# A fused encoder layer on eight cores: constants moved behind the band's units, and folded rows loaded over all 128 partitions

## What was changed

The bias table and its parts are loaded behind the first halves of x and of the weights, which come in two pieces and no longer in four. The bias, the sinks and `valid` are issued behind unit 23, where the bias stood behind unit 9 and the others behind unit 16. The rotary tables and the gains of the queries and keys move from behind units 11 and 12 to behind units 16 to 18; `h` moves from behind unit 13 to behind unit 30, and `p` with the later gains from behind unit 18 to behind unit 31. The folded rows come in one DMA over 128 partitions and not in two over 64, the bias in four DMAs over 128 partitions and not in two over 64. The mean square of the own tokens is no longer computed from `h`: it is taken from `x_ms` with two small matmuls. The rest of the diff lowers the numbers that are waited for.

```diff
             def load_folded(dst, src, done):
-                for s in range(2):
-                    sp.dma_start(dst[rows(s), :], src[:, s * FOLD:(s + 1) * FOLD]).then_inc(consts_in[done], 16)
+                sp.dma_start(dst, src.rearrange("t (s c) -> s t c", s=2)).then_inc(consts_in[done], 16)
...
                 sp.wait_ge(bias_out, 16)
-                for s in range(2):
-                    skewed = bass.AP(tensor=bias_scratch.tensor, offset=s * PITCH + REL0 - OWN0 - (TOK - 1),
-                                     ap=[[1, TOK], [2 * PITCH, HEADS // 2], [1, BAND]])
-                    sp.dma_start(bias[rows(s), :, :], skewed).then_inc(bias_in, 16)
+                for n in range(HEADS // 2):
+                    skewed = bass.AP(tensor=bias_scratch.tensor, offset=2 * n * PITCH + REL0 - OWN0 - (TOK - 1),
+                                     ap=[[PITCH, 2], [1, TOK], [1, BAND]])
+                    sp.dma_start(bias[:, n, :], skewed).then_inc(bias_in, 16)
...
-            for k in range(CB):
-                part = slice(k * P, (k + 1) * P)
-                sp.dma_start(raw[:, 0, :].rearrange("p (t c) -> p t c", t=TT)[:, :, part], x_v[:, :, part]).then_inc(first_x_in[k], 16)
-                sp.dma_start(raw_of(0)[:, cols(k)], weights[0, :, cols(k)]).then_inc(first_w_in[k], 16)
-                if k == 1:
-                    load_bias_parts()
+            for n in range(2):
+                part, half = slice(n * 2 * P, (n + 1) * 2 * P), slice(n * FOLD, (n + 1) * FOLD)
+                sp.dma_start(raw[:, 0, :].rearrange("p (t c) -> p t c", t=TT)[:, :, part], x_v[:, :, part]).then_inc(first_x_in[n], 16)
+                sp.dma_start(raw_of(0)[:, half], weights[0, :, half]).then_inc(first_w_in[n], 16)
             load_x(1)
+            load_bias_parts()
...
-                if u == 9:
-                    load_bias()
-                if u == 11:
+                if u == 16:
                     sp.dma_start(cos[:, :, :], c_cos.rearrange("(t p) c -> p t c", p=P)).then_inc(consts_in["rope"], 16)
+                if u == 17:
                     sp.dma_start(sin[:, :, :], c_sin.rearrange("(t p) c -> p t c", p=P)).then_inc(consts_in["rope"], 16)
-                if u == 12:
+                if u == 18:
                     sp.dma_start(qk_gain[:, 0, :], q_norm_g.to_broadcast([P, HD])).then_inc(consts_in["qk_g"], 16)
                     sp.dma_start(qk_gain[:, 1, :], k_norm_g.to_broadcast([P, HD])).then_inc(consts_in["qk_g"], 16)
-                if u == 13:
-                    load_folded(h, x[OWN0:OWN0 + TOK, :], "h")
-                if u == 16:
+                if u == U_OUT - 1:
+                    load_bias()
                     sp.dma_start(sinks[:, :], sink_logits.to_broadcast([P, HEADS])).then_inc(consts_in["sinks"], 16)
                     sp.dma_start(valid[:, :], c_valid.to_broadcast([P, BAND])).then_inc(consts_in["valid"], 16)
-                if u == 18:
+                if u == U_OUT + 6:
+                    load_folded(h[:, :], x[OWN0:OWN0 + TOK, :], "h")
+                if u == U_OUT + 7:
                     sp.dma_start(p_tok[:, :], p).then_inc(consts_in["p"], 16)
...
                 if k == KT - 1:
                     pe.wait_ge(xt_done, KT)
-                    norm_sum(N_X, 1)
...
                         unit(q_unit(n), B_Q, xt[:, n, OWN0:OWN0 + TOK], n == 0, n == KT - 1)
+                        if n == KT - 3:
+
+                            pe.wait_ge(x_mean, 1)
+                            for s in range(2):
+                                last = pe.matmul(bank[rows(s), B_NORM, 0:1], ident[:, 0:TOK], x_ms[:, OWN0 // P:OWN0 // P + 1],
+                                                 start=True, stop=True)
+                            last.then_inc(norm_mm, 1)
...
-                if k == KT - 3:
-                    act.wait_ge(consts_in["h"], 32)
-                    act.activation(junk[:, :], h[:, :], ACT.Square, accum_out=sumsq[:, N_X, 0:1]).then_inc(h_squared, 1)
...
-            folded_mean(N_X)
+            dve.wait_ge(norm_mm, N_X + 1)
+            dve.tensor_copy(ms[:, N_X:N_X + 1], bank[:, B_NORM, 0:1]).then_inc(norm_mean, 1)
```

More of the change, by code:

```diff
@@ L226, in build @@
         slot_in = [sem(f"slot_in{s}") for s in range(SLOTS)]
-        first_x_in, first_w_in = ([sem(f"first_{a}_in{b}") for b in range(CB)] for a in "xw")
+        first_x_in, first_w_in = ([sem(f"first_{a}_in{b}") for b in range(2)] for a in "xw")
         last_in = [sem(f"last_in{b}") for b in range(CB)]
@@ L348, in _ @@
                 if u == late:
-                    load_folded(gate, ple_norm_g.to_broadcast([TOK, D]), "ple_g")
-                    load_folded(final_gain, final_norm_g.unsqueeze(0).to_broadcast([TOK, D]), "final_g")
+                    load_folded(gate[:, :], ple_norm_g.to_broadcast([TOK, D]), "ple_g")
+                    load_folded(final_gain[:, :], final_norm_g.unsqueeze(0).to_broadcast([TOK, D]), "final_g")
             sp.wait_ge(*used(BEFORE[UNITS - 1][1]))
@@ L388, in _ @@
             pool.wait_ge(sink_ready, 2)
-            pool.wait_ge(bias_in, 32)
+            pool.wait_ge(bias_in, 16 * HEADS // 2)
             pool.wait_ge(consts_in["valid"], 16)
@@ L410, in _ @@
             pool.wait_ge(h_added, 6)
-            pool.wait_ge(consts_in["final_g"], 32)
+            pool.wait_ge(consts_in["final_g"], 16)
             pool.tensor_tensor(y[:, COLS:FOLD], h[:, COLS:FOLD], final_gain[:, COLS:FOLD], ALU.mult).then_inc(f_gained, 1)
@@ L425, in transpose_x @@
                 if k < CB:
-                    pe.wait_ge(first_x_in[k], 16)
+                    pe.wait_ge(first_x_in[k // 2], 16)
                 elif k % CB == 0:
@@ L610, in _ @@
                         pe.wait_ge(p_ready, 1)
-                        norm_sum(N_MLP, 2)
+                        norm_sum(N_MLP, 1)
                 if c == 0:
@@ L626, in _ @@
                     if c == 0 and k == FB:
-                        norm_sum(N_PLE, 3)
+                        norm_sum(N_PLE, 2)
             transpose_h(2)
@@ L634, in _ @@
                 if k == FB // 2:
-                    norm_sum(N_GATE, 4)
+                    norm_sum(N_GATE, 3)
             for b in (0, 2, 1, 3):
@@ L640, in _ @@
                     last.then_inc(gate_mm, 1)
-            norm_sum(N_FINAL, 6)
+            norm_sum(N_FINAL, 5)
         @block.scalar
@@ L654, in halves_of @@
                 if u == 0:
-                    act.wait_ge(first_w_in[s], 16)
+                    act.wait_ge(first_w_in[s // 2], 16)
                 elif s % GROUPS == 0:
@@ L1000, in add_to_h @@
                 dve.wait_ge(*used(unit_))
-                dve.wait_ge(consts_in["h"], 32)
+                dve.wait_ge(consts_in["h"], 16)
                 for half in range(2):
@@ L1025, in _ @@
                     dve.wait_ge(norm_ready, N_PLE + 1)
-                    dve.wait_ge(consts_in["ple_g"], 32)
+                    dve.wait_ge(consts_in["ple_g"], 16)
                     for half in range(2):
@@ L1038, in _ @@
             folded_mean(N_FINAL)
-            dve.wait_ge(consts_in["final_g"], 32)
+            dve.wait_ge(consts_in["final_g"], 16)
             dve.wait_ge(norm_ready, N_FINAL + 1)
```

## The computation

```python
u = rmsnorm(h, attn_norm_g)
proj = u @ w_in                      # q, k, v of head groups A and B
oa = global_axial_attention(...)     # per-head norms of q and k, rotary
ob = window_sink_attention(...)      # |i-j| <= 128, relative bias, sink logit
h = h + concat([oa, ob]) @ w_out
m = rmsnorm(h, mlp_norm_g)
h = h + square(relu(m @ w_up)) @ w_down
e = rmsnorm(p @ ple_w, ple_norm_g)
h = h + sigmoid(rmsnorm(h, gate_norm_g) @ w_gate) * e
return rmsnorm(h, final_norm_g)
```

## Where the time went without the edit

| | before |
|---|---|
| median of 3 runs | 641.79 us (640.47 to 643.65) |
| profiled execution, its own time | 643.08 us |
| its span on the slowest core | 641.3 us (cores 629.7 to 641.3) |
| TensorE matmul busy | 487.0 us, 76% |
| VectorE, ScalarE, GpSimd busy | 96.4, 86.9, 17.4 us |
| read from HBM | 202.68 MB, 317 GB/s over the span |
| chain that ended last | DMA 58%, TensorE 21% |

### Profiler output for the unedited kernel

How to read it: one execution, slowest core, us unless ns; L and a number is a source line. 1 busy time by engine, 2 the same in 40 slices (tenths; PEclk the granted TensorE clock), 3 DMA queues, 4 the chain that set the end, 5 groups by cost and what they waited for, 6 DMA issues and landing times.

```text
span 641.3 us, 4911 instructions; the slowest of 8 cores (629.7 to 641.3 us)
## 1 busy us (share of the span) xinstructions
PE 487.0 (76%) x2018; PEld 197.2 (31%) x2018; DVE 96.4 (15%) x176; ACT 86.9 (14%) x208; POOL 17.4 (3%) x23
## 2 busy tenths in 40 slices
PE   8999979799999999866667666666666667666763
PEld 4464555588343333211112111112111112112111
DVE  4242256663401000000000000000000000001002
ACT  3241335472310002000000000001000001001002
POOL 0000222100000000000000000000000000000001
PEclk9998898889888889899999999999999999999897
DMA  7999999974899999999999999999999999999981
GB/s 171 344 331 288 268 358 343 340 272 190 250 331 323 342 339 349 346 348 332 338 346 345 344 346 326 345 342 347 346 336 333 344 347 349 346 323 343 343 300 39
DMA packets 35126, 203.55 MB, mean 317 GB/s; under 512 B 4144, under 2 KB 8304, under 8 KB 11552
## 3 DMA queue, kind: packets, MB, share of 16 engines
q1 hardware_dynamic: 34944, 202.98, 93.8%
q10 hardware_dynamic: 160, 0.26, 0.1%
HBM read 202.68 MB, written 0.54 MB: 317 GB/s over the span
## 4 chain that ended last, share of the span: by engine, by line
DMA 58%; PE 21%; DVE 1%; ACT 1%; issue 0%; POOL 0%; SPq 0%; POOLq 0%; DVEq 0%; ACTq 0%
DMA raw<-in_weights 37%; PE bank L421 13%; DMA raw_late<-in_weights 11%; DMA raw_last<-in_weights 10%; PE bank L443 1%; PE bank L446 1%; PE bank L449 1%; PE bank L542 1%; PE bank L523 1%; PE bank L531 1%; PE bank L500 0%; SPq L289 0%; PE bank L533 0%; ACT junk L692 0%; POOL q_rstd L406 0%
## 5 line engine op out<-in xcount | busy, mean ns | idle before, releaser
L421 PE MATMUL bank<-raw,act_b 128*64 128x512 f32 x416 | 105.0, 632 | 36.6 <-DMA raw<-in_weights 35.7
L421 PE MATMUL bank<-raw,act_a 128*64 128x512 f32 x368 | 91.0, 623 | 36.9 <-DMA raw<-in_weights 36.6
L421 PE MATMUL bank<-raw_late,act_a 128*64 128x512 f32 x200 | 50.6, 630 | 24.7 <-DMA raw_late<-in_weights 24.4
L421 PEld LDWEIGHTS bank<-raw,act_b 128*64 128x64 f32 x416 | 28.0, 141 | 104.5 <-issue 62.2
L421 PE MATMUL bank<-raw_late,act_b 128*64 128x512 f32 x176 | 43.1, 615 | 16.8 <-DMA raw_late<-in_weights 16.8
L421 PEld LDWEIGHTS bank<-raw,act_a 128*64 128x64 f32 x368 | 24.2, 140 | 102.0 <-DMA raw<-in_weights 63.6
L1020 DVE TENSOR_SCALAR y<-bank,rstd 128x512 f32<-128x512 f32 x4 | 3.0, 750 | 289.3 <-PE bank L421 289.3
L792 ACT ACTIVATE y<-bank,rstd 128x512 f32<-128x512 f32 x4 | 2.8, 688 | 313.8 <-PE bank L421 313.8
L443 PE MATMUL bank<-w_hi,x_hi 128*128 128x512 f32 x112 | 35.8, 438 | 5.5 <-ACT w_hi L658 5.5
L421 PE MATMUL bank<-raw,xt 128*64 128x512 f32 x128 | 34.4, 688 | 3.8 <-DMA raw<-in_weights 3.8
L446 PE MATMUL bank<-w_lo,x_hi 128*128 128x512 f32 x112 | 32.7, 410 | 0.8 <-DVE w_lo L834 0.8
(11 more groups left out here) (137 smaller groups left out, 258.5 us busy)
## 6 DMA issues: line engine op xcount, KB each, us to landing
raw<-in_weights SPq DMA_DIRECT2D x122, 1024.0 KB, 32.8
raw_late<-in_weights SPq DMA_DIRECT2D x48, 1024.0 KB, 33.3
raw_last<-in_weights SPq DMA_DIRECT2D x14, 1024.0 KB, 33.2
raw<-in_x SPq DMA_DIRECT2D x3, 1024.0 KB, 15.2
raw<-in_weights SPq DMA_DIRECT2D x8, 256.0 KB, 14.9
raw<-in_x SPq DMA_DIRECT2D x4, 256.0 KB, 5.6
bias<-bias_scratch SPq DMA_DIRECT2D x2, 384.0 KB, 9.2
h<-in_x SPq DMA_DIRECT2D x2, 256.0 KB, 13.4
```

The costliest lines, as they stand in the source:

```text
L421: last = pe.matmul(bank[rows(b // 2), banks[b % 2], :], act, raw_of(u)[:, cols(b)], start=start, stop=stop)
```

## Timing with the edit

Change in run time: +6.9%.

The changed kernel takes 685.37 us (684.23 to 687.43, 4 runs), the kernel before 641.13 us beside it: the ratio is 1.069, with a 95% interval of 1.0637 to 1.0742. It is slower by 44 us; 649 had been forecast. In some executions the cores of one die are granted a lower clock and take longer: ratios and intervals leave such runs out, the medians do not.

What follows compares the result with a forecast made beforehand. The weight stream was taken to bound the kernel only in part, its late slots waiting for TensorE in the band. 641.8 + 11.5 (late band) - 4 (given back) = 649 us, range 642.5 to 655 us.

Steps and rivals of the forecast that it cites:

- The direction: Whole kernel: slower than the kernel before, chance 0.78; within 0.5% had 0.12 and faster 0.10.
- The fuller transfers of the two gains save perhaps 1 us: Loads of the two gains: their new transfers fill better and give back perhaps 1 us.
- those of the bias and of `h` no longer slow the stream: Loads of bias and `h`: no longer badly filled, so `valid` lands near 106 us instead of about 108.7.
- `valid` behind unit 23 delays `x_rstd`, since GpSimd works in order: GpSimd before the band: `valid` lands later and is added before `x_rstd`, which starts near 110 us instead of 98.4.
- 11.5: Start of the band: TensorE begins near 118 us instead of 106.3, about 11.5 us late, and the slots with it.
- the 108.7 of the count of bytes: Landing of `valid`: 6.8 MB more ahead of it at 343 GB/s are 19.9 us, so about 108.7 us.
- the 106 that the prediction went by: Landing of `valid`: near 106 us when badly filled transfers of bias and `h` no longer slow the stream.
- The way to the other side: Landing of `valid`: before about 95 us, small transfers overtaking queued weights, giving 639 us; chance of faster 0.10.
- The first stage 3 us sooner: First stage, without `h` and bias (1.3 MB): TensorE could finish its first 16 steps perhaps 3 us sooner.
- 7.9 us from `x_rstd` to the first band matmul: Before the band: keys and values must leave their banks first, taking 7.9 us, so TensorE starts near 118 us.
- About 3 us given back by the clock of a rested TensorE: Band of 55 us: TensorE rests before it and may be granted more than 0.88, giving back about 3 us.

## Looking back

### Why the prediction was wrong

The direction was right, and so was one of the two causes. The main one was missed, and the time was 36 us over the forecast.

**The main cause: the new form of the bias, of `h` and of the two gains.** One DMA for both partition halves has a source with an outermost dimension of 2, and it runs on two of the 16 DMA engines. In the changed kernel the share falls to 0.13 or 0.14 of 16 engines, 45 to 55 GB/s, behind the bias and behind `h`, and SyncE is held 25.45 us in the issue of four bias DMAs, so that nothing reaches the other fourteen. With only the forms put back (two DMAs per transfer, one for each partition half) the ratio to the kernel before falls from 1.069 to 1.0237, 29 us of the 44; with only the forms put into the kernel before it takes 682.77 us against 642.78. That it is the outermost dimension, and not the reading of the bias by heads, was shown by the bias in eight DMAs of 64 rows: the same rows in the same order by head were issued in 8.23 us, and the kernel took 667.65 us. The Trainium skill ("DMA: Bandwidth & Descriptors", section "Why a DMA increments its semaphore by 16 and not by 1") states that a DMA runs on the largest number of engines, up to 16, that divides the slowest dimension that isn't 1 of both sides; these are 128 partitions and 2 here, and so two engines. The trace agrees with its 0.13.

**"The fuller transfers of the two gains save perhaps 1 us", and those of the bias and of `h` no longer slow the stream.** This is the step that failed. The prediction took 128 partitions in a DMA for a sign that it fills the engines, gave it a saving, and had no row for the new form. With the gains queued, the share of the transfers fell to 0.15 in the changed kernel (the last number but one of this stretch from 236 to 240 us). In the kernel before it stayed at 0.97 to 1.06 from 205 to 230 us, behind its gains.

```profile
236.00:240.00 4.00, 3.75 (x17) 1.36 (x17) 1.29 (x2) 0.98 (x2) 0.00 (x0) 0.81 0.15 57
```

With the bias put right and `h` and the gains left as changed, 12 us remained above the kernel with all forms put back, and TensorE waited 13.9 us for a unit queued behind the gains.

**`valid` behind unit 23 delays `x_rstd`, since GpSimd works in order.** This holds, and it would not have saved the forecast: with the forms put back alone the kernel took 657.77 us, still over the 655 of its range. There `x_rstd` started at 114.07 us, where the prediction said 110 and the kernel before had 98.42. With GpSimd's order changed as well, the addition behind the inverse roots, it started at 89.69 us, and the ratio fell from 1.0237 to 0.990. So the wait costs 22 us, where the prediction had 11.5. Two terms were mis-sized. GpSimd could go on at about 110.2 us, when the sinks, issued just ahead of `valid`, had landed; that is 1.5 us after the 108.7 of the count of bytes and 4 after the 106 that the prediction went by. And the prediction measured only against the old start of `x_rstd`, not against the one that the faster first stage would have allowed. The way to the other side, small transfers that overtake the queued weights and land before 95 us, did not show: the sinks are 4 KB and took 30.3 us from issue to landing.

**The first stage 3 us sooner.** `x_ms` was written at 90.4 us and not at 98.1, nearly 8 us sooner. The stretch from 25 to 75 us goes with it: TensorE was busy for all 50 us, before for 45.9, and from 50 to 75 us the stream moved 329 GB/s and not 278. The gain was real but not reached, as `x_rstd` waited for the bias.

**7.9 us from `x_rstd` to the first band matmul, for the banks to be emptied.** The rows were misread here. In the kernel before TensorE was busy with the queries until the band began:

```profile
98.62 7.77 PE L421 MATMUL bank<-raw,xt 128*64 128x512 f32 x32
106.31 1.07 PE L443 MATMUL bank<-w_hi,x_hi 128*128 128x512 f32 x3
```

With the forms put back the step took 6.1 us, 114.07 to 120.16, with TensorE idle. So the band began 13.9 us late, not 15.7.

**About 3 us given back by the clock of a rested TensorE.** This was luck where it seems to fit. With the forms put back the last slots of the band were released at 173.71 us against 160.79 before, 12.9 us late where `x_rstd` was 15.7 late. Of these 2.8 us, 1.8 are the step above; the band itself took 53.6 us and not 54.5, 0.9 us less, at a granted clock of 1.00 (2.4 GHz) from 150 us on. Nor is the rest shown as the cause of that clock: with GpSimd's order changed as well TensorE waited only 3.1 us ahead of the band, the clock was also 1.00 from 125 us on, and the band took 53.8 us. The end came 15 us late; where the other 2 us arose is open.

**The sum.** In shares of the ratio: the whole change with the old forms and GpSimd freed (its addition behind the inverse roots) -0.010 (interval -0.014 to -0.006), the wait on GpSimd +0.034, the forms +0.045, which makes 1.069. The shares depend on the order, for the two causes overlap. With GpSimd freed first, the forms cost 0.062 (0.990 against 1.052) and the wait the 0.017 that are left; the forms are the larger in either order. Of the forms, the bias alone costs 0.019 above the kernel with all forms put back, and `h` and the gains 0.018; these two sum to 24 of the 29 us, and the other 5 are within what the intervals leave open. How `h` and the gains share theirs was not tried. With GpSimd's order alone changed, the kernel still took 679.42 us, and TensorE waited 30.9 us for a unit behind the gains.

### What to carry to other kernels

Before two DMAs are merged into one, look at the outermost dimension of both sides of what comes out. In a profile, a share of the DMA engines that sinks to a plain fraction such as 2/16, while the issuing engine sits in a DMA instruction for many microseconds, is the sign of a transfer on few engines. When a constant is moved later, follow the in-order engine that consumes it, and ask what stands behind that wait; here an addition whose result the kernel before first used at 167 us held a root that could be taken at 90. Put what is needed late behind what is needed early on the consumer too: here that took the later loads from a cost of 2.4% to a gain of 1%, with the transfers in their old form.

### What the runs showed of the hardware

- Two engines alone carried 45 to 55 GB/s, 23 to 27 GB/s each, more than the 21.4 that each of the 16 carries at 343 GB/s. Next to a full stream of 343 GB/s that is 6 to 8 times less.
- A DMA on few engines does its damage through the queue: four small bias DMAs held SyncE's issue for 25 us in the changed kernel, and for 10.96 us with the new forms in the kernel before; behind `h` the issue of one weight unit took 26.24 us. The other engines worked off what they had queued until 94 us, 18 us after the first bias DMA was issued, and then ran dry.
- While one core starved, its neighbour ran above the usual rate. In the changed kernel, from 222 to 232 us, core 3 moved 417 GB/s and core 2 had 92 GB/s at a share of 0.29; the usual rate of a full stream is near 345. It did not hold the other way round: from 232 to 242 us core 3 had 125 GB/s, and core 2 moved 277 at a share of 1.02. No run tests this.
- TensorE's granted clock fell to 0.50, the level of 1.2 GHz, during the 41 us in which it did nothing, and the first band matmuls ran at it: three took 1.62 us at 140 us, and 0.93 us at 144 us.
